# First modulation taken by rows of its matrix, and the first projection fed feature by feature

### Which function is being tuned?

```python
mod = c @ w_ada[l] + b_ada[l]                  # c: 1 x 1024, w_ada: 1024 x 3072
shift, scale, gate = jnp.split(mod, 3, axis=-1)
h = _rmsnorm(x, norm_g[l]) * (1.0 + scale[:, None, :]) + shift[:, None, :]
proj = h @ w_in[l]                             # 256 x 1024 times 1024 x 6152
...
```

### What was edited?

The four chunks of `w_ada` become blocks of 256 rows by 2048 columns, each loaded as two transfers of 128 rows (8 KB pieces) with a semaphore each, and x is loaded ahead of them. Each group of 128 rows is multiplied as it lands: four column tiles hold the four quarters of 512 columns, summed over the eight row groups in PSUM. One copy and four small products, with four columns of the identity in place of the column of constants, then give all of shift and scale. ScalarE and VectorE write `hT` by feature group, both token halves of each, and signal each group; the first half of the first unit of the projection waits for one group at a time, in the order 0, 4, 1, 5, 2, 6, 3, 7, which all stationary units now use.

```diff
--- before.py
+++ after.py
@@ -208,6 +208,8 @@
             return k * (16 * GROUPS) + 16 * (fill + 1)
 
 
+        ada_in = [sem(f"ada_in{s}") for s in range(RING)]
+        h0_a, h0_v = sem("h0_a"), sem("h0_v")
         ring_in = [sem(f"ring_in{s}") for s in range(RING)]
         mring_in = [sem(f"mring_in{s}") for s in range(2 * ITEMS)]
         mring_free = sem("mring_free")
@@ -248,7 +250,7 @@
 
         w_in, w_in2 = t["w_in"][0], t["w_in_2"][0]
         ada, ada2 = t["w_ada"][0], t["w_ada_2"][0]
-        chunks = [colchunk(ada, n * W5) for n in range(4)]
+        chunks = [(ada[k * 2 * P:(k + 1) * 2 * P, 0:4 * W5].rearrange("(c p) n -> p c n", p=P), (2, 4 * W5)) for k in range(4)]
         PROJ0, MODQ = len(chunks), 10
 
         proj_cols = [512, 0, 1024, 1536, 2560, 2048, 3072, 3584] + [4104 + n * W5 for n in range(4)]
@@ -362,11 +364,12 @@
         @block.sync
         def _(sp):
             sp.dma_start(cst[:, 0:2 * P], t["constants"][:, 0:2 * P]).then_inc(ld_id, 16)
-            for n in range(NCH):
-                if n == 1:
-                    sp.dma_start(x3, t["x"][0].rearrange("(i p) d -> p i d", p=P)).then_inc(ld_x, 16)
-                if n >= RING:
-                    sp.wait_ge(*read_by[n - RING])
+            sp.dma_start(x3, t["x"][0].rearrange("(i p) d -> p i d", p=P)).then_inc(ld_x, 16)
+            for k in range(4):
+                sp.dma_start(cview(k)[:, 0:1, :], chunks[k][0][:, 0:1, :]).then_inc(ada_in[k], 16)
+                sp.dma_start(cview(k)[:, 1:2, :], chunks[k][0][:, 1:2, :]).then_inc(ring_in[k], 16)
+            for n in range(RING, NCH):
+                sp.wait_ge(*read_by[n - RING])
                 sp.dma_start(cview(n), chunks[n][0]).then_inc(ring_in[n % RING], 16)
             w1, w3, w2 = t["w1_2"][0], t["w3_2"][0], t["w2_2"][0]
 
@@ -485,18 +488,31 @@
             pe.wait_ge(ld_rowsA, 48)
             pe.transpose(ps[:, 7, 0:40], rowsA[0:40, :], cst[0:40, C_ID:C_ID + 40]).then_inc(cols_tr, 1)
             pe.wait_ge(c1_ok, 1)
-            for n in range(4):
-                mod_product(n, 4, mod_raw)
-                pe.wait_ge(mod_ok, n + 1)
-                for m in range(4):
-                    mm = pe.matmul(ps[:, 0, 4 * n + m:4 * n + m + 1], modt[:, m * P:(m + 1) * P],
-                                   cst[:, C_INV:C_INV + 1], start=True, stop=True)
-                mm.then_inc(ab_done, 1)
-                if n < TI:
-                    to_features(xn3, n, n + 1)
-                if n == 2:
+            for c in range(DC):
+                pe.wait_ge((ada_in, ring_in)[c % 2][c // 2], 16)
+                for j in range(4):
+                    mm = pe.matmul(ps[32 * j:32 * j + 32, 4, :], c32[:, c * 32:(c + 1) * 32],
+                                   cview(c // 2)[:, c % 2, j * W5:(j + 1) * W5], start=c == 0, stop=c == DC - 1,
+                                   skip_group_check=True)
+                if c % 2:
+                    mm.then_inc(mod_raw, 1)
+                if c in (3, 4):
+                    to_features(xn3, c - 3, c - 2)
+                if c == 5:
                     pe.wait_ge(ld_rowsB, 16 * 11)
                     pe.transpose(ps[:, 7, 0:116], rowsB[0:116, :], cst[0:116, C_ID:C_ID + 116]).then_inc(cols_tr, 1)
+            pe.wait_ge(mod_ok, 1)
+            for m in range(4):
+                mm = pe.matmul(ps[:, 0, m:16:4], modt[:, m * P:(m + 1) * P], cst[:, C_ID:C_ID + P:32], start=True, stop=True)
+            mm.then_inc(ab_done, 1)
+
+            FIRST_ORDER = [0, 4, 1, 5, 2, 6, 3, 7]
+
+            def first_ready(c):
+
+                if c % 4 == 3:
+                    return (hta_done, htv_done)[c // 4], 2
+                return (h0_a, h0_v)[c // 4], c % 4 + 1
 
             def stationary_unit(n, half, between=None):
 
@@ -504,7 +520,9 @@
                 for m2 in range(2):
                     if between is not None and m2 == 1:
                         between()
-                    for c in range(DC):
+                    for c in FIRST_ORDER:
+                        if units[0] == 1 and m2 == 0:
+                            pe.wait_ge(*first_ready(c))
                         mm = pe.matmul(ps[:, b, m2 * 256:(m2 + 1) * 256],
                                        cview(n)[:, c, (2 * half + m2) * P:(2 * half + m2 + 1) * P],
                                        hT3[:, c, :], start=c == 0, stop=c == DC - 1, skip_group_check=True)
@@ -652,8 +670,6 @@
                 fox_tr[k] = trs[0]
                 p_transposes(k, k % 2, fx_fs)
 
-            pe.wait_ge(hta_done, 2)
-            pe.wait_ge(htv_done, 2)
             fox_tr = {}
             for u in range(26):
                 if u < 24:
@@ -1100,8 +1116,15 @@
             for i in range(TI):
                 squares(xn3[:, i, :], x3[:, i, :], D, ssum[:, i:i + 1])
             act.wait_ge(ab_ok, 1)
-            for i in range(TI):
-                to_hT((ab[:, 0:8], ab[:, 8:16]), i, i + 1)
+            act.wait_ge(xt_done, 2)
+            for c in range(4):
+                for i in range(TI):
+                    ins = act.activation(hT3[:, c, i * P:(i + 1) * P], ps[:, (2, 5)[i], c * P:(c + 1) * P], ACT.Identity,
+                                         scale=ab[:, c:c + 1], bias=ab[:, 8 + c:9 + c])
+                    if c == 3:
+                        ins.then_inc(hta_done, 1)
+                if c < 3:
+                    ins.then_inc(h0_a, 1)
 
             act.wait_ge(colB_ok, 1)
             act.activation(colB[:, 120:128], colB[:, 0:8], ACT.Exp, scale=-1.0).then_inc(c2_e, 1)
@@ -1416,21 +1439,24 @@
             r = root(ssum[:, 0:2])
             for i in range(TI):
                 dve.tensor_scalar(xn3[:, i, :], x3[:, i, :], r[:, i:i + 1], None, ALU.mult).then_inc(xn_done, 1)
-            for n in range(4):
-                if n == 3:
-                    dve.wait_ge(cols_tr, 2)
-                    dve.tensor_copy(colB[:, 0:116], ps[:, 7, 0:116]).then_inc(colB_ok, 1)
-                dve.wait_ge(mod_raw, n + 1)
-                if n:
-                    dve.wait_ge(ab_done, n)
-                dve.tensor_copy(modt[:], ps[:, 4, :]).then_inc(mod_ok, 1)
-            dve.wait_ge(ab_done, 4)
+            dve.wait_ge(cols_tr, 2)
+            dve.tensor_copy(colB[:, 0:116], ps[:, 7, 0:116]).then_inc(colB_ok, 1)
+            dve.wait_ge(mod_raw, 4)
+            dve.tensor_copy(modt[:], ps[:, 4, :]).then_inc(mod_ok, 1)
+            dve.wait_ge(ab_done, 1)
             dve.tensor_tensor(ab[:, 8:16], ps[:, 0, 0:8], colA[:, 8:16], ALU.add)
             link(dve.tensor_tensor(ab[:, 0:8], ps[:, 0, 8:16], colA[:, 16:24], ALU.add))
             dve.scalar_tensor_tensor(ab[:, 0:8], ab[:, 0:8], 1.0, colA[:, 32:40], ALU.add, ALU.mult).then_inc(ab_ok, 1)
             dve.wait_ge(ab_ok, 1)
-            for i in range(TI):
-                to_hT((ab[:, 0:8], ab[:, 8:16]), i, i + 1)
+            dve.wait_ge(xt_done, 2)
+            for c in range(4, DC):
+                for i in range(TI):
+                    ins = dve.tensor_scalar(hT3[:, c, i * P:(i + 1) * P], ps[:, (3, 6)[i], (c - 4) * P:(c - 3) * P],
+                                            ab[:, c:c + 1], ab[:, 8 + c:9 + c], ALU.mult, ALU.add)
+                    if c == DC - 1:
+                        ins.then_inc(htv_done, 1)
+                if c < DC - 1:
+                    ins.then_inc(h0_v, 1)
             dve.wait_ge(colB_ok, 1)
             dve.tensor_scalar(colB[:, 117:118], colB[:, 112:113], QSCALE, None, ALU.mult)
             dve.wait_ge(c2_e, 1)
```

### What does the profiler show before the change?

The page is one execution under the profiler, slowest core; times in us unless marked ns, Lnnn a source line. Parts: engine busy times, 40 slices in busy tenths (PEclk is TensorE's granted clock), DMA queues, the critical chain, the costliest instruction groups (busy, mean ns, idle before and its releaser), DMA issues.

```text
span 1480.5 us, 14457 instructions
## 1 busy us (share of the span) xinstructions
PE 1046.9 (71%) x5797; PEld 509.6 (34%) x5797; DVE 467.2 (32%) x950; ACT 166.6 (11%) x408; POOL 56.0 (4%) x86
## 2 busy tenths in 40 slices
PE   5999999998999878464665656645646566456465
PEld 2767655343455543221222212212212122122121
DVE  1346486443365544111212202112112021121121
ACT  0132222011231220000000000000000000000000
POOL 3000220002011000000000000000000000000000
PEclk8999999999998989787878878878878788788788
DMA  9946656655723748999999999999999999999996
GB/s 338 387 172 231 241 211 227 227 97 180 241 100 114 292 170 347 429 428 428 428 428 428 428 428 428 428 428 428 428 428 428 428 428 428 428 428 428 428 427 264
DMA packets 82510, 506.67 MB, mean 342 GB/s; under 512 B 5591, under 2 KB 10991, under 8 KB 58789
## 3 DMA queue, kind: packets, MB, share of 16 engines
q1 hardware_dynamic: 78880, 496.22, 82.0%
q0 software_dynamic: 3520, 9.86, 2.8%
q10 hardware_dynamic: 68, 0.02, 0.0%
HBM read 502.58 MB, written 3.51 MB: 342 GB/s over the span
## 4 chain that ended last, share of the span: by engine, by line
PE 46%; DMA 45%; DVE 4%; SPq 3%; issue 1%; ACT 1%; DVEq 0%
DMA arena<-in_w_dram 21%; DMA flex<-in_w_dram 21%; PE ps L519 15%; PE ps L1001 8%; PE ps L1026 5%; PE ps L508 5%; DMA ring<-in_w_in_dram 2%; SPq L379 2%; SPq L385 1%; PE ps L976 1%; PE ps L756 1%; PE ps L471 1%; DMA x_sb<-in_x_dram 1%; PE ps L1044 1%; PE ps L640 1%
## 5 line engine op out<-in xcount | busy, mean ns | idle before, releaser
L1001 PE MATMUL ps<-arena 128*32 128x512 f32 x768 | 259.4, 666 | 98.4 <-DMA flex<-in_w_dram 95.5
L1001 PE MATMUL ps<-ring,arena 128*32 128x512 f32 x1024 | 259.8, 665 | 97.7 <-DMA arena<-in_w_dram 96.7
L519 PE MATMUL ps<-ring,flex 128*128 128x512 f32 (+1 forms) x496 | 218.3, 594 | 6.5 <-DMA ring<-in_w_in_dram 5.4
L1026 PE MATMUL ps<-arena 128*32 128x512 f32 x384 | 145.7, 730 | 66.2 <-DMA flex<-in_w_dram 65.5
L1026 PE MATMUL ps<-ring,arena 128*32 128x512 f32 x512 | 145.8, 732 | 64.4 <-DMA arena<-in_w_dram 63.6
L519 PEld LDWEIGHTS ps<-ring,flex 128*128 128x128 f32 x496 | 94.3, 195 | 111.3 <-issue 103.1
L1001 PE MATMUL ps<-flex,arena 128*32 128x512 f32 x256 | 129.2, 663 | 0.0
L1001 PEld LDWEIGHTS ps<-ring,arena 128*32 128x32 f32 x1024 | 66.1, 121 | 178.2 <-issue 176.9
L1001 PEld LDWEIGHTS ps<-arena 128*32 128x32 f32 x768 | 60.4, 121 | 177.8 <-issue 172.0
L1995 DVE TENSOR_TENSOR arena<-ps,grow 128x1024 f32<-128x1024 f32 x15 | 18.4, 1225 | 261.4 <-PE ps L1026 261.4
L508 PE MATMUL ps<-flex,ring 128*128 128x256 f32 x384 | 88.1, 387 | 3.5 <-ACT flex L1096 3.5
(11 more groups left out here) (380 smaller groups left out, 1048.2 us busy)
## 6 DMA issues: line engine op xcount, KB each, us to landing
ring<-in_w_dram SPq DMA_DIRECT2D x92, 2048.0 KB, 19.8
arena<-in_w_dram SPq DMA_DIRECT2D x69, 2048.0 KB, 24.1
flex<-in_w_dram SPq DMA_DIRECT2D x23, 2048.0 KB, 28.6
ring<-in_w_ada_dram SPq DMA_DIRECT2D x18, 2048.0 KB, 9.3
ring<-in_w_in_dram SPq DMA_DIRECT2D x17, 2048.0 KB, 10.5
ring<-in_w_out_dram SPq DMA_DIRECT2D x4, 2048.0 KB, 8.8
ring<-in_w_dram SPq DMA_DIRECT2D x16, 512.0 KB, 13.7
arena<-in_w_dram SPq DMA_DIRECT2D x12, 512.0 KB, 12.5
```

Of the source, the lines that this page charges most:

```text
L519: mm = pe.matmul(ps[:, b, 0:n], lhs3[:, c, i * P:(i + 1) * P], rhs[:, c, :], start=c == 0, stop=c == kc_ - 1, skip_group_check=True)
L1001: mm = pe.matmul(ps[32 * e:32 * e + 32, g, :], xe3[:, c, 32 * e:32 * e + 32], mslot(slots[e])[:, c * W5:(c + 1) * W5], start=c == 0, stop= ...
L1026: mm = pe.matmul(ps[32 * e:32 * e + 32, 2 + n, :], actT3[:, j, 32 * e:32 * e + 32], mslot(slots[e])[:, o:o + W5], start=j == 0, stop=j == ...
```

### How fast was the old version?

| what | value |
|---|---|
| median of 3 runs | 1488.43 us |
| profiled execution | 1482.28 us |
| its span | 1480.5 us |
| PE busy | 1046.9 us (71%) |
| DVE busy | 467.2 us (32%) |
| ACT busy | 166.6 us (11%) |
| chain that ended last | PE 46%, DMA 45%, DVE 4%, SPq 3% |
| HBM traffic | 342 GB/s over the span |

### Did it help?

New time over old: 0.9971, so close to no change.

| kernel | median | runs | lowest to highest |
|---|---|---|---|
| before | 1484.29 us | 20 | 1478.44 to 1489.04 |
| changed | 1479.96 us | 20 | 1476.78 to 1485.32 |

The ratio is 0.9971 with an interval of 0.9959 to 0.9984: faster by 4.3 us or 0.29%, with 2.4 to 6.1 us inside the interval. The 1488.43 us known before the change came from three runs that lay high. The profiled execution of the changed kernel took 1483.9 us (span 1482.2 us), near the top of its 20 runs, while the one shown of the kernel before took 1482.28 us. So the two traces set side by side show no gain at their ends; they are read here by stage.

A forecast was written before the change was run, and what follows sets the result against it. A chain of small TensorE and VectorE steps, not loads, was taken as the bound. Start 40.8 to about 33 us gains 8 us, less 0 to 1: from 1488.4 to about 1481 us, between 1475 and 1486 us.

The forecast's parts named there:

- within 0.3%: Whole kernel: the case of a time within 0.3% of before, chance 0.2, against 0.75 for faster and 0.05 for slower.
- a chain of small steps, and not the loads, bounded the start: Before the first projection: four column blocks multiplied, copied and turned in line, then 2.91 us of feature writes, start at 40.81 us.
- two of the products ran at half clock: Column-block products before the first projection: two of them at half clock, 3.62 us against 1.90 us.
- the last rows land at 27 us and the first `w_in` block at 32 to 33 us: Opening loads: last rows at about 27 us; 2.1 MB projection block some 5 us behind at 394 GB/s, the new bound.
- the features would be ready near 32 us: After the last rows: half a chunk's product (1 to 2 us), copy, small products, additions, first feature writes, about 4 us together.
- feeding the projection by feature group adds little: First projection unit: the wait by feature group adds little where the block of weights comes last.
- the shift is carried along whole: After the first unit: TensorE busy 108.60 of 109 us, loads at 260 GB/s, so the earlier start is kept whole.
- Low clock in the first unit: First projection unit: 8.75 us before, partly at low clock; as much or slightly more expected, price 0 to 2 us.
- The other side, 1486.5 us: Opening: rows land at 30 us or later, half clock costs first units 4 to 5 us, gain 2 us; within 0.3%, chance 0.2.
- the experts' stream cannot hold the shift back: Experts' stage: its first loads wait for slots that TensorE frees, 31.3 us in one wait, so it cannot hold back the gain.

### Why was the prediction right in its direction and wrong in its size?

The prediction was 1481 us, a gain of 7.4 us on 1488.4 us, between 1475 and 1486 us. The time, 1479.96 us, is in the range, but partly by luck: over 20 runs the kernel before takes 1484.29 us, so the gain is 4.3 us, little more than half, and at 0.29% it lies just inside the class "within 0.3%" that had a chance of 0.2.

**Main cause.** Multiplying `w_ada` by rows as they land, with features handed over one group at a time, starts the first projection 5.0 us sooner (35.85 us against 40.81 us; 35.71 against 40.19 in a second pair of traces). The projection cannot keep all of this, because its third unit needs the second block of `w_in` (the projection has 26 units, two to a block). Where TensorE had to wait for that block, it was in at 57.92, 57.95 and 58.08 us in three forms of the changed kernel (with small loads moved, with its clock held up by dummy products, and as it stands in a second trace), and at 59.95 us in the kernel before with its clock held up in the same way, the one trace of it that had to wait: this floor moved by 2 us only. That is about what the higher rate of the first 30 us is worth, by an estimate: 22 GB/s more over 30 us are 0.7 MB, or 1.7 us at 396 GB/s.

The wait has a second price. In all four traces with one (2.6 to 3.9 us), TensorE's clock fell to half at it or within 2 us behind it, and in none of the six without. There the way from the third unit to the first attention scores took 35.3 to 36.4 us in place of 33.3 us. So a lead of 2 us at this floor, over a kernel before that did not have to wait, is worth nothing at the scores: the changed kernel got there at 93.1 and 93.4 us in two traces, the kernel before at 93.4 us in one. In the other it got there at 97.2 us, because a stretch at half clock behind its forget-gate products, which nothing hides there, made its second unit end at 63.9 us and not at 60.1 us. The pairs stand 0 to 4.1 us apart at the scores, and the medians 4.3 us at the end.

How these traces add up to the 4.3 us of the medians is not shown. With 3.1 MB of GpSimd's loads moved out of the way and TensorE kept at full clock in both kernels, the wait for the block disappeared, the distance of the first units (35.97 and 41.21 us) was kept at the third (53.3 and 58.6 us), and the kernels took 1476.81 and 1480.52 us, 3.7 us apart. With the clock kept up but the loads left in place, the third units stood 2.0 us apart and the medians, 1481.97 and 1482.0 us, not at all.

**That a chain of small steps, and not the loads, bounded the start: right.** In the changed kernel the products wait for their rows and the start for a load. Loading x first alone, with the column blocks kept, gave 1.2 us of the 5.0 (39.66 us) and 1482.48 us. That two of the products ran at half clock mattered little: in a second trace of the kernel before the clock was at 1.00 at 18 to 30 us, where it had been at 0.63, and the start came only 0.6 us sooner (40.19 us).

**That the last rows land at 27 us and the first `w_in` block at 32 to 33 us: wrong by 3 us.** They landed at 30.43 and 35.85 us. The rate of the first 30 us rose only from 326 to 348 GB/s. Part of the lag is the small loads on GpSimd's queue at 8 to 15 us: with nine of them moved behind the opening the rows were in at 28.31 us and the start was at 34.39 us. The third unit waited all the same for its block, to 57.92 us, and the time was 1481.08 us.

**That the features would be ready near 32 us: 2 us early.** From the landing of the last rows to the start of the feature writes 3.4 us passed (30.43 to 33.87 us), less than the 5 us that the forecast allowed (27 to 32 us); it was the landing that was late. That feeding the projection by feature group adds little is what the traces say too: all eight groups were written at 36.77 us, 0.9 us after the start at 35.85 us, and 1.7 us after it in a second trace (37.45 and 35.71 us). It was not tried alone.

**That the shift is carried along whole because TensorE is busy 108.60 of 109 us while the loads run at 260 GB/s: the step that failed.** It read a mean over 109 us as if it held at each place. In the kernel before the loads run at 397 GB/s at 30 to 60 us and at 228 GB/s at 80 to 100 us; it was done with its second unit at 60.1 us, and with its clock held up it had to wait for the block until 59.95 us, so it arrived just in time, and an engine that is just in time is busy all along and still has no room to be moved. The ring's queue was counted in the prediction, the 4.1 MB that GpSimd's queue moves at 30 to 60 us were not. GpSimd sends these loads when `w_ada` has been multiplied, so the change itself called them 4.0 us sooner (from 31.82 us, before from 35.81 us) and moved them along with TensorE toward the block. With 3.1 MB of them sent after the second unit the third started at 53.3 us with no wait, so the block was in by then, at least 4.7 us sooner than the 57.95 us at which it had landed. The Trainium skill, in "DMA: Bandwidth & Descriptors", section "Queues, rings and completion order", says that each DMA engine takes the queues it has work for in turn, packet by packet. The trace is in keeping with that, with 7.74 MB of the hardware queue and 4.11 MB of the software queue moved in the same 30 us; the order of single packets is not shown by it.

**Low clock in the first unit, priced at 0 to 2 us, of which the sum took 0 to 1: the cost was there, but it is not one number.** The first unit took 10.07 us and 8.77 us in two traces of the changed kernel and 8.75 and 9.83 us in two of the kernel before. More important is a second slow stretch behind the forget-gate products of 8 columns, which fell in one of two traces of either kernel (48.6 to 55 us, and 53 to 59 us). It lengthens the forget-gate products and the second unit from about 10.6 us to 14.0 us together. In the changed kernel that is hidden by the load for all but 1.7 us (59.8 against 58.1 us), in the kernel before it is paid in full (63.9 against 60.1 us). So these traces say that the change gains more in executions with a slow stretch there; how often there is one, two traces of each do not tell. The Trainium skill, in "TensorE: Matmul & The Clock Gate", section "What's actually happening", says of the start of a kernel that the number of slow matmuls differs from run to run of the same kernel. The two traces of either kernel here differ in the same way some 50 us behind the start.

**The other side, 1486.5 us, with rows landing at 30 us or later and TensorE at half clock in the first units: both halves of it happened** (30.43 us; 0.50 at 36 to 40 us), and the gain shrank to 4.3 us, not to 2 us. The 4 to 5 us that it put on the first units are there in one trace of the changed kernel: its first two units with the forget-gate products took 23.9 us (35.85 to 59.8 us), against 19.3 us in the kernel before (40.81 to 60.1 us). In the second trace they took 19.3 us too.

**That the experts' stream cannot hold the shift back: nothing speaks against it.** From the first product of that stage to the end of the span it took 928.0 us in both traces of the kernel before, and 928.6 and 928.5 us in the two of the changed kernel.

What stays open is the way behind the scores. With the clock held up and the loads moved, the changed kernel reached them at 87.3 us, 6 us sooner than it does as it stands, and its median was 1.1 us below that of the changed kernel in the same comparison (1476.81 and 1477.87 us). From the scores to the end of the span ten traces of all forms took 1383.7 to 1389.1 us, a spread larger than the gain. From the scores to the start of the experts' stage the two traces of the changed kernel took 460 us and those of the kernel before 459 and 457 us, with slow stretches at 226 or 246 us that the two of the kernel before lack. Both traces of the changed kernel come from executions (1483.9 us each) well above its median, so they do not tell whether a typical execution has these.

### What carries over to other kernels?

When a stage is moved forward, follow the next two or three buffers that it will ask for, and find when each lands; an engine that is busy all the time may be arriving just in time. Count all queues that run in that stretch, not only the one that carries the weights: here 3.1 MB of loads that nobody needed yet stood between a gain of 5 us at the start and a floor under the third unit that moved by 2 us. Ask also what the earlier stage calls sooner: these loads came 4 us earlier by the change itself. Take a second trace of the same kernel before you explain a few us by one: half-clock stretches moved the third unit of the unchanged kernel by 3.8 us. And compare the medians with the milestone each time, as a gain in the traces can be gone, or hidden in the scatter, at the end.

### What did the runs show of the hardware that was not expected?

- TensorE's clock fell to half while the engine was busy without a gap: in the changed kernel 2.00 of 2 us were busy at 46 to 48 us, all of it in weight loads of 128 columns with products of 8 columns, and from 48.6 us the granted clock was 0.50. It fell so in three of six traces that had these products in a stretch of their own, and stayed at 1.00 in the other three (one of them the changed kernel again, with the products at 44.3 to 47.8 us), so the products alone do not decide it. With the same 16 products set between large ones, it stayed at 1.00 there in all four kernels.
- A wait of 2.6 to 3.9 us for a load was followed by half clock in all four traces that had one before the third unit (0.50 at 58 to 60 us in one of them), and the two units behind it took 15.8 to 16.9 us in place of 14.06 us.
- Dummy products of 256 columns in the gap before the first unit held the clock: the first unit ran at full clock, 7.1 to 7.2 us, in all four kernels that had them, against 8.75 to 10.07 us in the others.
- With pieces of 8 KB in place of 2 KB the rate was little higher: at 18 to 30 us 406 GB/s against 386 GB/s.
